# Two queues for the wide weight transfers of a hybrid encoder block: the odd partitions' half issued by GpSimd

## The chip, the cores and the metric

The kernel runs on all 8 cores of one Trainium2 chip. The metric is the device time of one execution in microseconds, that of the slowest core. Each core handles 32 of the 256 positions and reads all weights for itself; the cores don't talk to each other.

## The reference, cut to what matters

One residual block over 256 positions with a model width of 2048, all float32:

```
h    = rmsnorm(x);  P = h @ w_in                    # 2048 x 5136: GLU a, GLU gate, z, xBC, dt
u    = silu(layernorm(depthwise_conv31(a * sigmoid(gate))))
y    = group_rmsnorm((ssd(silu(conv4(xBC)), dt) + D * x_heads) * silu(z))
x    = x + rmsnorm(concat[u, y] @ w_out)            # 2048 x 2048
h    = rmsnorm(x)
x    = x + rmsnorm((silu(h @ w_gate) * (h @ w_up)) @ w_down)   # d_ff = 5632
```

The weights come to about 197 MB for each core, and each of them is used once.

## The kernel before

The weights are streamed through one ring buffer in SBUF, `ring`, of 8 slots (`SLOTS`) of 4096 floats (`STEP`) per partition. The host lays the weights out as units. A unit of the input projection (kinds glu, c, block, z; 20 of them, in `MIX_ORDER`) is one slot wide and comes in one transfer of 128 rows of 16 KB. Behind them come the wide units, which take two slots each: 4 of w_out, 24 of w_ffn (gate and up together, in three passes of 8 units; the last pass is narrower, 6144 floats a row) and 10 of w_down. A wide unit comes in two transfers, one with the even partitions and one with the odd ones, each of 64 rows of up to 32 KB. The stream ends with three single-chunk units (w_last, 1 MB each) and two halves of a last chunk (w_end).

`transfers` is the list of all transfers t in this order (t = 0 to 19 for the input projection, from t = 20 two for each wide unit). Each slot has a semaphore, `part_loaded`, to which a transfer adds 16 when it has landed. SyncE works through the list in the loop at L317: for each transfer it waits until an earlier one has landed (`must_have_landed`: t-4 for wide units, t-3 for the others, so four or three are under way), then until the unit whose slots it overwrites has been multiplied (`must_be_free`, semaphore `multiplied`), and issues it (L325). All of them are in SyncE's one queue.

TensorE takes the units in the same order. `unit` (L755 and on, in the block of `pe`) waits for all parts of a unit before its first product. Lines that matter: L833 the products of column blocks, L887 those of z, L943 `row_product` for w_out and w_down, L1011 gate and up. TensorE also turns rows into columns in between, and waits for ScalarE and VectorE at a few places. GpSimd only fills constants at the start (L335 to L374); its last instruction makes `of_tile`. ScalarE issues two small loads of its own (params, post).

Of the kernel before, what the change touches and what calls it, by code (L numbers as in the profile page):

```python
# [54 lines left out]
WIDE, STEP = 8192, 4096  # L55
UNIT = -1
SLOTS = 8
# [39 lines left out]
def build(nc, x_win, x_own, params, post, w_dt, w_glu, w_c, w_blocks, w_z, w_out, w_ffn, w_down, w_last, w_end, out):  # L97
    ctx = ExitStack()
    with ctx:
        place = {"at": -(-nc.sbuf_base // 64) * 64}  # L100

        def sb(name, shape, at=None):
            size = 4
            for n in shape[1:]:
                size *= n
            size = -(-size // 32) * 32
            here = place["at"] if at is None else at
            if at is None:
                place["at"] += size
            return nc.alloc_sbuf_tensor_at(name, shape, F32, offset=here), here + size  # L110

        def keep(name, shape):
            return sb(name, shape)[0]

        def sem(name):
            return ctx.enter_context(nc.semaphore(name))

        ring = keep("ring", [P, SLOTS * STEP])
# [5 lines left out]
        post_rows, _ = sb("post_rows", [TILES, 2, RW], e)  # L124
        seg_rhs, e = sb("seg_rhs", [P, WH, HEADS, OWN], e)
        gate_buf, _ = sb("gate_buf", [P, NB * BANK], e)
        sq_work, e = sb("sq_work", [P, RW], e)
        glu_row, _ = sb("glu_row", [P, NB * BANK], e)
# [6 lines left out]
        c_prod, _ = sb("c_prod", [P, GROUPS, OWN, TAPS4], rows_at)  # L135
# [35 lines left out]
        turn_by, _ = sb("turn_by", [P, WH, P], turn_at)  # L171
# [22 lines left out]
        ps = ctx.enter_context(nc.psum_tensor("ps", [P, 8, BANK], F32))  # L194

        part_loaded = [sem(f"part_loaded{i}") for i in range(SLOTS)]
        multiplied = sem("multiplied")
        x_loaded = [sem(f"x_loaded{i}") for i in range(WH)]
        dtw_loaded, par_loaded = sem("dtw_loaded"), sem("par_loaded")
# [39 lines left out]
        def pcol(name, i, n=1):  # L239
            return par[:, PAT[name] + i:PAT[name] + i + n]  # L240

        def over(ap, n):

            return ap.unsqueeze(2).to_broadcast([P, ap.shape[1], n])


        stream = [({"glu": w_glu, "c": w_c, "block": w_blocks, "z": w_z}[kind][n], STEP) for kind, n in MIX_ORDER]
# [3 lines left out]
        for w, (_, width), k in zip(w_ffn, PASSES, PASS_K):  # L251
            AT_FFN.append(len(stream))
            stream += [(w[n], k * 2 * TILES * width) for n in range(KC // k)]
# [3 lines left out]
        stream += [(w_end[half], D // 2) for half in range(2)]  # L257


        unit_slots, transfers, lap = [], [], [0] * SLOTS  # L260
        turn = 0
        for n, (src, size) in enumerate(stream):
            wide = size > STEP
            turn += turn % 2 if wide else 0
            parts = []
            for q in range(2 if wide else 1):
                slot = (turn + q) % SLOTS
                lap[slot] += 1
                parts.append((slot, 16 * lap[slot]))
                transfers.append((n, slice(q, P, 2) if wide else slice(0, P), *parts[-1]))  # L270
            unit_slots.append((turn, parts))
            turn += len(parts)

        def must_have_landed(t):

            return t - (FLIGHT + 1 if stream[transfers[t][0]][1] > STEP else FLIGHT)

        def must_be_free(n):

            turn, parts = unit_slots[n]  # L280
            return max([m for m in range(n) if unit_slots[m][0] < turn + len(parts) - SLOTS], default=-1)

        SEG_BANKS = HEADS * OWN // BANK
        ACT_TURNS = (1, 4, 6)
# [27 lines left out]
        @block.sync  # L312
        def _(sp):
            for h in range(WH):
                sp.dma_start(x_rows[:, h, :], x_win[h * P:(h + 1) * P, :]).then_inc(x_loaded[h], 16)
            sp.dma_start(dt_cols[:, :, :], w_dt).then_inc(dtw_loaded, 16)
            for t, (n, rows, slot, landed) in enumerate(transfers):  # L317
                src, size = stream[n]
                at = unit_slots[n][0] % SLOTS * STEP
                if t >= FLIGHT:  # L320
                    _, _, earlier_slot, earlier_landed = transfers[must_have_landed(t)]
                    sp.wait_ge(part_loaded[earlier_slot], earlier_landed)
                if must_be_free(n) >= 0:
                    sp.wait_ge(multiplied, must_be_free(n) + 1)
                sp.dma_start(ring[rows, at:at + size], src[rows, :]).then_inc(part_loaded[slot], 16)  # L325
            sp.wait_ge(out_made, 1)
            sp.dma_start(out, h_row[:, :]).then_inc(stored, 16)
            sp.wait_ge(stored, 16)
# [4 lines left out]
        @block.gpsimd  # L333
        def _(pool):
            pool.memset(eps, EPS).then_inc(eps_set, 1)  # L335
            for table, value in ((ident, 0.0), (later, 1.0), (same_token, 0.0), (seen, 1.0), (delta, 0.0)):
                pool.memset(table[:], value).then_inc(blank, 1)
            pool.memset(dt_w[:, :, :], 0.0).then_inc(dtw_blank, 1)
            pool.memset(ones[:, :], 1.0).then_inc(consts, 1)
            pool.memset(mean_w[:, :], 1.0 / DC).then_inc(consts, 1)  # L340
            pool.memset(x_pad[:, :, 0:TAPS4 - 1], 0.0).then_inc(consts, 1)
            pool.wait_ge(blank, 5)
            pool.affine_select(out=ident[:, :], in_=ident[:, :], compare_op=ALU.not_equal, fill=1.0, base=0,
                               pattern=[[-1, P]], channel_multiplier=1).then_inc(consts, 1)

            pool.affine_select(out=later[:, :], in_=later[:, :], compare_op=ALU.is_gt, fill=0.0, base=0,
                               pattern=[[-1, P]], channel_multiplier=1).then_inc(consts, 1)

            pool.affine_select(out=seen[:, :], in_=seen[:, :], compare_op=ALU.is_ge, fill=0.0, base=P - OWN,
                               pattern=[[1, OWN]], channel_multiplier=-1).then_inc(consts, 1)  # L350

            pool.affine_select(out=delta[:, :], in_=delta[:, :], compare_op=ALU.not_equal, fill=1.0, base=OWN - P,
                               pattern=[[-1, OWN]], channel_multiplier=1).then_inc(consts, 1)

            for j in range(TILES):
                if j:
                    pool.wait_ge(consts, CONSTS - TILES + j)
                pool.affine_select(out=same_token[:, :, :], in_=same_token[:, :, :], compare_op=ALU.not_equal, fill=1.0,
                                   base=-j * OWN, pattern=[[0, TILES], [-1, OWN]], channel_multiplier=1).then_inc(consts, 1)

            pool.wait_ge(dtw_blank, 1)
            pool.wait_ge(dtw_loaded, 16)
            pool.tensor_copy(dt_w[:, :, 0:HEADS], dt_cols[:, :, :]).then_inc(dtw_padded, 1)

            pool.wait_ge(consts, CONSTS)
            pool.wait_ge(par_loaded, 16)
            pool.tensor_tensor(skip[:, :, :], over(pcol("d_skip", 0, HEADS), OWN),
                               delta[:, :].unsqueeze(1).to_broadcast([P, HEADS, OWN]), ALU.mult).then_inc(skip_made, 1)

            pool.wait_ge(own_made, 1)  # L370
            pool.memset(of_tile[:, :, :], 0.0).then_inc(of_tile_made, 1)
            pool.wait_ge(of_tile_made, 1)
            pool.affine_select(out=of_tile[:, :, :], in_=of_tile[:, :, :], compare_op=ALU.not_equal, fill=1.0, base=0,
                               pattern=[[-1, TILES], [0, OWN]], channel_multiplier=1).then_inc(of_tile_made, 1)  # L374

        @block.scalar
        def _(act):
# [109 lines left out]
            def row_squares(n, part, rows):  # L487

                sums, _, _ = row_stat(n)
                width = rows.shape[1]  # L490
                act.activation(sq_work[:, part * width:(part + 1) * width], rows, ACT.Square,  # L491
                               accum_out=sums[:, part:part + 1]).then_inc(sums_squared, 1)

            def row_root(n):
                _, rms, _ = row_stat(n)
                act.wait_ge(sums_joined, n + 1)
                act.activation(rms, ps[:, STAT_BANKS[n], n:n + 1], ACT.Sqrt, bias=eps, scale=1.0 / D).then_inc(rms_made, 1)
# [256 lines left out]
        def _(pe):  # L754
            def unit(n, q=0):  # L755

                turn, parts = unit_slots[n]
                if q == 0:
                    for slot, landed in parts:
                        pe.wait_ge(part_loaded[slot], landed)  # L760
                at, size = turn % SLOTS * STEP, stream[n][1]
                if size <= STEP:
                    return ring[:, at:at + size]
                return ring[:, at + q * size // 2:at + (q + 1) * size // 2]
# [353 lines left out]
```

## Time and profile before

| | |
|---|---|
| median of 3 runs | 601.27 us (600.54 to 601.78) |
| the profiled execution | 601.05 us |
| its span on the slowest core (core 4) | 599.3 us |
| PE, DVE, ACT, POOL busy | 363.9, 65.5, 53.6, 6.1 us |
| read from HBM by a core | 199.60 MB |

The span reaches from the first to the last instruction on the core; the 1.75 us beyond it are start and end of the execution. Busy times are sums over instructions of one engine. The DMA rate counts what the core's 16 DMA engines moved.

### The profile page before, as it was taken

How to read it: one execution, taken by the hardware profiler on the slowest of the kernel's cores; microseconds unless marked ns; L12 is line 12 of the kernel's file. 1: busy time of each engine (PE TensorE's matmuls, PEld its weight loads, DVE VectorE, ACT ScalarE, POOL GpSimd, SP SyncE). 2: the span in 40 equal slices, each digit the busy share in tenths (PEclk: the TensorE clock that was granted, in tenths of full speed). 3: DMA queues.
4: the chain of work that ended last, by engine and by line, in shares of the span. 5: the costliest groups of instructions: out<-in, count | busy, mean ns of one | idle time of the engine just before them, and what ended most of it. 6: DMA issues, size and time to landing. Idle time of an engine off the chain costs nothing.

```text
span 599.3 us, 5697 instructions; the slowest of 8 cores (596.4 to 599.3 us)
## 1 busy us (share of the span) xinstructions
PE 363.9 (61%) x2553; PEld 183.1 (31%) x2553; DVE 65.5 (11%) x124; ACT 53.6 (9%) x108; POOL 6.1 (1%) x26
## 2 busy tenths in 40 slices
PE   2999999999965534454355434446456443553346
PEld 2867568487621101111011101112112222221123
DVE  2241010377300100000000000000000000000001
ACT  3242010221420200000000000000000100000000
POOL 3000000000000000000000000000000000000000
PEclk9999999999977776776767776786776677677768
DMA  8999999999999999999999999999999999999994
GB/s 236 339 325 332 337 334 339 340 336 355 338 343 342 346 346 344 324 352 349 337 350 343 338 348 337 336 344 349 344 341 346 344 348 347 328 344 336 348 315 182
DMA packets 10431, 200.22 MB, mean 334 GB/s; under 512 B 1700, under 2 KB 1956, under 8 KB 2344
## 3 DMA queue, kind: packets, MB, share of 16 engines
q1 hardware_dynamic: 10256, 199.63, 97.8%
q8 instruction: 20, 0.33, 0.2%
q10 hardware_dynamic: 152, 0.24, 0.2%
q14 instruction: 3, 0.02, 0.0%
HBM read 199.60 MB, written 0.26 MB: 333 GB/s over the span
## 4 chain that ended last, share of the span: by engine, by line
DMA 78%; PE 21%; DVE 0%; ACT 0%; issue 0%; DVEq 0%; SPq 0%; ACTq 0%
DMA ring<-in_w_ffn 45%; DMA ring<-in_w_down 20%; PE ps L833 12%; DMA ring<-in_w_out 8%; PE ps L811 5%; DMA ring<-in_w_last 2%; PE ps L775 2%; DMA x_rows<-in_x_win 1%; PE ps L821 1%; DMA ring<-in_w_end 1%; PE ps L785 0%; PE ps L887 0%; DVE xs_t L533 0%; ACT x_t L398 0%; PE ps L848 0%
## 5 line engine op out<-in xcount | busy, mean ns | idle before, releaser
L1011 PE MATMUL ps<-ring,h_t 128*32 128x512 f32 (+1 forms) x768 | 128.7, 837 | 134.0 <-DMA ring<-in_w_ffn 134.0
L1011 PEld LDWEIGHTS ps<-ring,h_t 128*32 128x32 f32 x768 | 35.0, 155 | 225.8 <-issue 224.5
L943 PE MATMUL ps<-ring,hid_t 128*32 128x256 f32 x704 | 61.7, 522 | 67.2 <-DMA ring<-in_w_down 65.3
L833 PE MATMUL ps<-x_t,ring 128*128 128x256 f32 x384 | 84.6, 380 | 0.0
L833 PEld LDWEIGHTS ps<-x_t,ring 128*128 128x128 f32 x384 | 72.6, 190 | 12.5 <-issue 2.9
L943 PEld LDWEIGHTS ps<-ring,hid_t 128*32 128x32 f32 x704 | 31.2, 148 | 97.3 <-issue 89.8
L740 DVE TENSOR_TENSOR hidden<-ps,silu_gate 128x512 f32<-128x512 f32 (+1 forms) x3 | 1.9, 648 | 261.9 <-PE ps L1011 261.9
L811 PE MATMUL ps<-ring,x_t 128*64 128x512 f32 x128 | 28.3, 595 | 0.0
L519 ACT ACTIVATE silu_gate<-ps 128x512 f32<-128x512 f32 (+1 forms) x3 | 1.7, 561 | 240.6 <-PE ps L1011 240.6
L943 PE MATMUL ps<-ring,y_t 128*32 128x512 f32 x64 | 11.0, 850 | 13.2 <-DMA ring<-in_w_out 13.2
L775 PE MATMUL ps<-turn_by,x_rows 128*128 128x128 f32 x64 | 10.1, 336 | 11.0 <-DVE turn_by L543 11.0
L623 DVE SCALAR_TENSOR_TENSOR xs_t<-x_pad,par,xs_t 128x256 f32<-128x256 f32 x24 | 11.6, 485 | 45.8 <-ACT x_pad L422 45.2
L747 DVE TENSOR_TENSOR scaled<-ps,post_g 128x256 f32<-128x256 f32 x2 | 0.8, 425 | 129.1 <-ACT sq_work L491 129.1
L811 PEld LDWEIGHTS ps<-ring,x_t 128*64 128x64 f32 x128 | 8.8, 137 | 17.3 <-issue 17.3
L491 ACT ACTIVATE sq_work<-ps 128x256 f32<-128x256 f32 (+1 forms) x3 | 1.4, 454 | 140.3 <-PE ps L943 140.3
L775 PEld LDWEIGHTS ps<-turn_by,x_rows 128*128 128x128 f32 x64 | 9.9, 250 | 10.9 <-issue 10.9
L596 DVE TENSOR_TENSOR taps_prod<-u_near,par 128x992 f32<-128x992 f32 x8 | 9.5, 1190 | 3.5 <-ACT u_near L448 3.3
L600 DVE TENSOR_REDUCE u<-taps_prod 128x32 f32<-128x992 f32 x8 | 9.5, 1186 | 0.3
L943 PEld LDWEIGHTS ps<-ring,y_t 128*32 128x32 f32 x64 | 2.8, 151 | 20.8 <-issue 20.8
L420 ACT ACTIVATE xs_t<-ps,par 128x256 f32<-128x256 f32 x8 | 4.5, 563 | 44.8 <-PE ps L833 44.8
L887 PE MATMUL ps<-ring,x_t 128*32 128x256 f32 x128 | 7.5, 381 | 0.0
L943 PE MATMUL ps<-ring,u 128*32 128x512 f32 x64 | 7.5, 595 | 0.0
(157 smaller groups left out, 140.2 us busy)
## 6 DMA issues: line engine op xcount, KB each, us to landing
ring<-in_w_ffn SPq DMA_DIRECT2D x32, 2048.0 KB, 24.6
ring<-in_w_down SPq DMA_DIRECT2D x20, 2048.0 KB, 24.5
ring<-in_w_ffn SPq DMA_DIRECT2D x16, 1536.0 KB, 18.2
ring<-in_w_glu SPq DMA_DIRECT2D x8, 2048.0 KB, 19.3
ring<-in_w_out SPq DMA_DIRECT2D x8, 2048.0 KB, 24.4
ring<-in_w_blocks SPq DMA_DIRECT2D x6, 2048.0 KB, 18.8
ring<-in_w_z SPq DMA_DIRECT2D x4, 2048.0 KB, 18.7
ring<-in_w_c SPq DMA_DIRECT2D x2, 2048.0 KB, 18.8
```

What stands on the lines that cost most here:

```text
L420: act.activation(dst, src, ACT.Identity, bias=pcol("xb", i), scale=pcol("xw", i * TAPS4 + TAPS4 - 1)).then_inc(x_first, 1)
L596: dve.tensor_tensor(taps_prod[:, :, :], windows(u_near[:, b, at:at + 1], [1, OWN], [1, TAPS]), pcol("dw_w", b * TAPS, TAPS).unsqueeze(1).t ...
L600: dve.tensor_reduce(u[:, b, :], taps_prod[:, :, :], AXIS_X, ALU.add).then_inc(conv_done, 1)
L623: dve.scalar_tensor_tensor(dst, x_pad[:, m % 2, k:k + WIN], pcol("xw", i * TAPS4 + k), dst, ALU.mult, ALU.add).then_inc(x_tap, 1)
L740: dve.tensor_tensor(hidden[:, i % 2, 0:width], ps[:, pass_banks(i)[1], 0:width], silu_gate[:, i % 2, 0:width], ALU.mult).then_inc(hid_made, 1)
L775: last = pe.matmul(ps[:, q, i * P:(i + 1) * P], x_rows[:, h, (k0 + i) * P:(k0 + i + 1) * P], turn_by[:, h, :], start=True, stop=True)
L811: last = pe.matmul(near_tile(NB * g + b, j), x_t[:, k, WIN - NEAR:WIN], w[:, i, g, b, j, :], start=(k == 0), stop=(k == KC - 1))
L821: last = pe.matmul(near_tile(C_BANK, j)[:, 0:CW], x_t[:, k, WIN - NEAR:WIN], w[:, i, j, :], start=(k == 0), stop=(k == KC - 1))
L833: last = pe.matmul(ps[:, block_bank(m), 0:WIN], w[:, b, k, :], x_t[:, k, :], start=(k == 0), stop=(k == KC - 1))
L887: last = pe.matmul(tile(Z_BANK, j)[:, 0:GPT * GW], x_t[:, k, WIN - OWN:WIN], w[:, i, j * GPT * GW:(j + 1) * GPT * GW], start=(k == 0), sto ...
L943: last = pe.matmul(tile(bank, j)[:, 0:width], chunk, w[:, i, j, b, :], start=(first and i == 0), stop=(final and i == len(chunks) - 1))
L1011: last = pe.matmul(tile(pass_banks(i)[g], j)[:, 0:width], h_t[:, k, :], w[:, g, j, :], start=(k == 0), stop=(k == KC - 1))
```

## The change

The odd partitions' transfers of the wide units are issued by GpSimd, in the same order, behind its constants; they go into GpSimd's own queue. SyncE skips them and issues everything else as before. Both follow the same two rules (`must_have_landed`, `must_be_free`), so four wide transfers are under way over both queues together. The odd transfers get semaphores of their own (`odd_loaded`), and TensorE waits for a unit's semaphores as before. Rows, sizes, order and slots of the transfers stay the same.

```diff
         part_loaded = [sem(f"part_loaded{i}") for i in range(SLOTS)]
+        odd_loaded = [sem(f"odd_loaded{i}") for i in range(SLOTS)]
...
-        unit_slots, transfers, lap = [], [], [0] * SLOTS
+        unit_slots, transfers = [], []
+        lap = {signal.num: 0 for signal in part_loaded + odd_loaded}
...
             for q in range(2 if wide else 1):
-                slot = (turn + q) % SLOTS
-                lap[slot] += 1
-                parts.append((slot, 16 * lap[slot]))
+                signal = (odd_loaded if q else part_loaded)[(turn + q) % SLOTS]
+                lap[signal.num] += 1
+                parts.append((signal, 16 * lap[signal.num]))
...
+        def by_pool(t):
+
+            n, rows, _, _ = transfers[t]
+            return rows.step == 2 and rows.start == 1
...
-            for t, (n, rows, slot, landed) in enumerate(transfers):
+            for t, (n, rows, signal, landed) in enumerate(transfers):
+                if by_pool(t):
+                    continue
                 src, size = stream[n]
                 at = unit_slots[n][0] % SLOTS * STEP
                 if t >= FLIGHT:
-                    _, _, earlier_slot, earlier_landed = transfers[must_have_landed(t)]
-                    sp.wait_ge(part_loaded[earlier_slot], earlier_landed)
+                    _, _, earlier, earlier_landed = transfers[must_have_landed(t)]
+                    sp.wait_ge(earlier, earlier_landed)
                 if must_be_free(n) >= 0:
                     sp.wait_ge(multiplied, must_be_free(n) + 1)
-                sp.dma_start(ring[rows, at:at + size], src[rows, :]).then_inc(part_loaded[slot], 16)
+                sp.dma_start(ring[rows, at:at + size], src[rows, :]).then_inc(signal, 16)
...
+            for t, (n, rows, signal, landed) in enumerate(transfers):
+                if not by_pool(t):
+                    continue
+                src, size = stream[n]
+                at = unit_slots[n][0] % SLOTS * STEP
+                _, _, earlier, earlier_landed = transfers[must_have_landed(t)]
+                pool.wait_ge(earlier, earlier_landed)
+                if must_be_free(n) >= 0:
+                    pool.wait_ge(multiplied, must_be_free(n) + 1)
+                pool.dma_start(ring[rows, at:at + size], src[rows, :]).then_inc(signal, 16)
...
                 if q == 0:
-                    for slot, landed in parts:
-                        pe.wait_ge(part_loaded[slot], landed)
+                    for signal, landed in parts:
+                        pe.wait_ge(signal, landed)
```

## Rows read from the trace of the kernel before

**Rows 1.** The page's first line: span, and the spans of all cores.
```profile
span 599.3 us, 5697 instructions; the slowest of 8 cores (596.4 to 599.3 us)
```

**Rows 2.** The page's 40 slices of 15 us: busy tenths of DMA, rate.
```profile
DMA  8999999999999999999999999999999999999994
GB/s 236 339 325 332 337 334 339 340 336 355 338 343 342 346 346 344 324 352 349 337 350 343 338 348 337 336 344 349 344 341 346 344 348 347 328 344 336 348 315 182
```

**Rows 3.** The page's queue table: packets, MB, share of 16 engines' span.
```profile
q1 hardware_dynamic: 10256, 199.63, 97.8%
```

**Rows 4.** Stages: length, busy of PE, PEld, DVE, ACT, POOL, clock, DMA, GB/s.
```profile
60.00:100.00 40.00, 40.00 (x184) 26.77 (x183) 5.51 (x12) 4.59 (x11) 0.00 (x0) 1.00 1.00 337
180.00:580.00 400.00, 192.65 (x1419) 65.94 (x1410) 4.89 (x9) 8.07 (x15) 0.00 (x0) 0.72 1.00 342
300.00:340.00 40.00, 20.51 (x112) 5.57 (x116) 0.00 (x0) 0.60 (x1) 0.00 (x0) 0.67 1.01 347
540.00:580.00 40.00, 17.05 (x196) 8.77 (x192) 0.00 (x0) 0.00 (x0) 0.00 (x0) 0.74 0.99 338
577.00:594.00 17.00, 9.07 (x132) 4.54 (x128) 0.12 (x1) 0.47 (x2) 0.00 (x0) 0.80 0.74 271
```

**Rows 5.** The chain of waits in order of time: start, us, what.
```profile
136.16 23.45 DMA ring<-in_w_out
...
588.92 4.95 DMA ring<-in_w_end
```

**Rows 6.** The page's DMA issues: count, KB each, median us to landing.
```profile
ring<-in_w_ffn SPq DMA_DIRECT2D x32, 2048.0 KB, 24.6
ring<-in_w_down SPq DMA_DIRECT2D x20, 2048.0 KB, 24.5
ring<-in_w_ffn SPq DMA_DIRECT2D x16, 1536.0 KB, 18.2
ring<-in_w_out SPq DMA_DIRECT2D x8, 2048.0 KB, 24.4
...
out_rows<-h_row SPq DMA_DIRECT2D x1, 256.0 KB, 2.0
```

**Rows 7.** SyncE's issues, 110 to 143 us: start, us; one with its landing.
```profile
115.97 0.33 SPq L325 DMA_DIRECT2D ring<-in_w_z  x1
...
ring<-in_w_z SPq DMA_DIRECT2D x1, 2048.0 KB, 18.2
...
127.88 0.47 SPq L325 DMA_DIRECT2D ring<-in_w_out  x1
...
140.90 0.47 SPq L325 DMA_DIRECT2D ring<-in_w_out  x1
```

**Rows 8.** SyncE's waits: us in total, times, longest.
```profile
SPq L325 <- DMA ring<-in_w_ffn: 244.3, 48, 7.0
```

**Rows 9.** GpSimd's last instruction in the timeline: start, us.
```profile
25.10 0.30 POOL L373 TENSOR_SCALAR_AFFINE_SELECT of_tile<-of_tile 4x128 f32<-4x128 f32 x1
```

**Rows 10.** SyncE's first issue, and the rate in 0 to 6 us, 40 slices.
```profile
0.81 0.85 SPq L315 DMA_DIRECT2D x_rows<-in_x_win  x2
...
GB/s 0 0 0 0 0 0 0 0 0 0 0 0 109 0 0 0 437 55 164 218 218 211 273 121 156 235 418 363 332 387 344 332 332 242 235 363 133 78 223 211
```

**Rows 11.** TensorE's timeline, 100 to 240 us: start, us, idle before and releaser.
```profile
144.85 7.07 PE L833 MATMUL ps<-x_t,ring 128*128 128x256 f32 x32
...
177.28 5.20 PE L943 MATMUL ps<-ring,y_t 128*32 128x512 f32 x32 [5.97 <-DMA ring<-in_w_out]
...
202.06 6.45 PE L1011 MATMUL ps<-ring,h_t 128*32 128x512 f32 x32 [1.08 <-DMA ring<-in_w_ffn]
```

**Rows 12.** SyncE's issues, 570 to 584 us: the first and last w_last.
```profile
570.77 0.34 SPq L325 DMA_DIRECT2D ring<-in_w_last  x1
...
583.19 0.33 SPq L325 DMA_DIRECT2D ring<-in_w_last  x1
```

**Rows 13.** The rate in 560 to 600 us, 40 slices of 1 us.
```profile
GB/s 229 328 360 393 295 426 262 360 360 426 295 360 328 295 410 287 303 295 303 287 270 377 336 221 180 254 393 418 377 307 242 274 57 12 0 0 0 88 174 0
```

## Prediction

> **What bounds the kernel now.** I read the spans first: the eight cores end within 596.4 to 599.3 us [rows 1], so none stands apart and the page of core 4 speaks for all. Next the 40 slices: DMA is in its top tenth in every slice but the first and the last [rows 2]. The queue table says whose transfers these are: 97.8% of the 16 engines' span is the one queue of SyncE [rows 3]. The table by stage shows how even that is: in the stretches of 40 us from 60 us to 580 us the DMA share is 0.99 to 1.01 and the rate 337 to 347 GB/s; 180 to 580 us as a whole has 342 GB/s and PE busy 192.65 of 400 us [rows 4]. The reader should see that the narrow transfers (128 rows of 16 KB, 337 GB/s in 60 to 100 us) and the wide ones (64 rows of 32 KB, 342 GB/s) differ by 1.5% only: the rate hardly depends on how a unit is cut. The chain agrees: up to 136.11 us it runs through PE, but there DMA was full as well [rows 2]; from 136.16 to 593.87 us it goes from landing to landing of ring [rows 5]. So bytes over rate set the time, and the change matters only if it (a) alters the rate, (b) lets the 16 engines run dry, or (c) adds work before the first or behind the last landing.
>
> **The change, part by part.** W0 to W3 are the units of w_out, D8 and D9 the last two wide units of w_down; t counts the transfers, and t=17 to 19 are the last two z units and the last block unit. The wide units are 4 of w_out, 24 of w_ffn and 10 of w_down: 38 odd parts leave SyncE's queue for GpSimd's, and 38 even ones stay. That is 60 transfers of 2,048 KB and 16 of 1,536 KB [rows 6], 151 MB, which at 342 GB/s is 441 us.
>
> *Issue.* SyncE gives up 38 issues of 0.47 us [rows 7], 18 us of its queue. It waits for landings almost all of the time (244.3 us on w_ffn alone, [rows 8]), and four transfers of 6.1 us are under way when it issues: 0 us gained. GpSimd's last instruction of before ends at 25.40 us [rows 9], and its first odd transfer isn't due before 127.9 us, so nothing is queued behind its waits. Its price per issue isn't shown. Lower bound 0.33 us (SyncE's cheapest, [rows 7]); upper bound 2.0 us, the whole of the store of 256 KB, issue to landing [rows 6]. I take 1 us, nearest to what SyncE's first bytes need [rows 10]. A queue of two parts at half the rate each has 12.2 us of work left when a part lands, so an issue is hidden up to about 12 us: 0 us.
>
> *Latency.* No row has a transfer of GpSimd. From SyncE, x_rows is issued at 0.81 us and the first bytes are moving at 1.8 us [rows 10], so 1 us; the store of 256 KB needs 2.0 us in all [rows 6]. Both are below 12.2 us: 0 us.
>
> *The change-over at w_out.* Here the order of arrival changes. Before, W0 odd left at 127.88 us, when t=17 had landed, and queued behind t=18 (issued at 115.97 us, 18.2 us to landing), the block unit, whose landing released W1 odd at 140.90 us, and W0 even [rows 7]. Afterwards W0 odd leaves at the same moment but is alone in its queue. If the 16 engines share evenly between two queues, W0 odd takes half of the rate for 12.5 us, up to about 140.5 us. t=18 lands then too, not at 134.2 us, and the block unit at 147, not 140.9 us. PE takes up that block unit at 144.85 us [rows 11]: it waits 2 us. What is late next: W1 odd, released by the block unit, goes beside W0 even; both land at 159.2 us. From there GpSimd's queue runs one unit ahead of SyncE's, and each unit is complete one part (6.1 us) later than before: W2 at 183.4 instead of 177.3 us. Nothing is lost by it as long as the engines stay full, because the odd part of the next unit has landed by then. The 2 us on PE end in its wait of 5.97 us before W2 [rows 11].
>
> *Slots.* GpSimd now asks for a slot half a unit earlier against PE: when unit n is complete, it issues the odd part of n+3, which needs unit n-1 multiplied. Unit n-1 came 12.2 us before and PE needs 6.45 us for one [rows 11]; 5.7 us are spare. At the start the odd part of W3 waits some 2 us for block unit 5, with W2 odd under way: 0 us.
>
> *The tail.* It alone isn't free of risk. Before, the three w_last transfers left one behind each landing, 6 us apart, the first at 570.77 and the last at 583.19 us [rows 12]. With GpSimd one part ahead, D9 odd lands at 577 and D9 even at 583 us, and only then do the second and third w_last leave, with 1 MB (3.1 us) ahead of them instead of 2 MB. Latency of 1 to 2 us fits in; engines that ran ahead idle a little. In 577 to 594 us the DMA share is already only 0.74 [rows 4]. Bounds 0 and 2.0 us (the whole time of the store); nearest to the 1 us of the first bytes, from which most is covered: I take 0.5 us.
>
> *Rate with two queues.* Not shown by before, and the largest unknown. The stretches go from 338 to 347 GB/s [rows 4]. If 342 became 347, the 441 us would lose 6.4 us; if it became 338, they would gain 5.2 us. Single slices of 1 us reach 393 to 426 GB/s [rows 13], so the engines can move more than they get, and something outside the core's queue holds the mean. I take 342 again: 0 us. The Trainium skill, "DMA: Bandwidth & Descriptors", section "Issuing engines are not separate DMA queues", says that transfers of all issuing engines run on the same 16 DMA engines and that issuing on several saves only issue time; by it too this term is 0 us. No row of before has two busy queues to test it.
>
> **Sum.** 599.3 us span and 1.75 us around it, 601.05 us; + 0 (issue) + 0 (latency, slots, change-over) + 0.5 (tail) + 0 (rate) = 601.55 us. The median of the runs is 601.27, 0.22 above this execution: 601.8 us.
>
> **Rivals.**
> *1, slower: the software queue drags.* If GpSimd's transfers move less evenly over the 16 engines than SyncE's, each landing waits for the slowest, and both parts are needed for a unit. For it: the margin over the full rate is in the queue only (12.2 us per part), and a steady loss isn't made up by depth. Against: full slices at 342 GB/s while the engines can do 393 and more, a reserve of 15% before an engine limits. It decides once the mean falls by 0.3% (1 GB/s, 1.3 us of 441). At 338 GB/s: 607 us; at twice that loss 612 us. The Trainium skill's same page, section "Latency and other measured facts", reports DMA engines 7 and 15 as usually slower and puts it, as a guess, to the descriptors that GpSimd keeps in SBUF; that would be this rival, and no row of before shows it.
>
> *2, faster: two queues keep the memory busier.* With two rings an engine has two rows at hand. For it: slices of 393 to 426 GB/s [rows 13], and one of 324 in the page [rows 2]. Against: narrow and wide cuts give the same rate to 2%, and all stretches lie within 338 to 347. At 347 GB/s: 595.4 us.
>
> *3, slower: engines run dry at the change-over or in the tail.* If GpSimd's waits let its queue empty with SyncE's short, 1 to 3 us are lost at 140 us and at 583 us: 603 to 605 us. For it: the 0.74 share of the tail. Against: the 12.2 and 5.7 us of cover.
>
> **How the numbers follow.** A measurement of this kernel can tell about 0.2% (1.2 us) from no change, so "same" is 600.1 to 602.5 us. No change 0.45 (forecast, own range 600.1 to 602.8); rival 1 0.24; rival 2 0.20; rival 3 0.11. Of the forecast's 0.45 about 0.03 lies just over the bound for the tail's upper end, and of rival 2 some 0.02 and of rivals 1 and 3 some 0.03 are too small to be told: faster 0.18, same 0.47, slower 0.35. The range takes in rival 2 whole (595.4) and rival 1 to one and a half times the price of 338 GB/s (609): 595.4 to 609.0 us; some 0.15 stays outside.
>
> **What would show it.** A second queue with about 75.5 MB and the first with 124 MB; DMA share still 0.99 to 1.01 and 340 to 345 GB/s from 180 to 580 us; SyncE's even transfers still about 24.5 us to landing; even and odd parts landing in pairs 12.2 us apart, the odd ones of the next unit beside the even ones; the block unit multiplied some 2 us late near 145 us; w_last issued second and third together near 583 us; no new wait of PE on an odd part alone. The prediction is wrong if the mean rate moves by more than 1 GB/s, if GpSimd's issues take over 12 us each, or if the share dips under 0.98 anywhere between 60 and 577 us.

## The result and the profile after

The changed kernel took 606.32 us (median of 6 runs), the kernel before on the same chip 600.81 us: a ratio of 1.0091, with a 95% interval of 1.0076 to 1.0107. That is 5.5 us slower. It lies inside the range (595.4 to 609.0 us), but the likeliest case, no change, didn't come; it came out slower, by the mechanism of the third rival. (One of the 6 runs was slow, at 618.29 us, with the cores of one die at a lower clock; the ratio leaves it out.)

The page of core 0, the slowest: first line, 40 slices (DMA's busy tenths, rate) and queues. They answer to [rows 1 to 3].

```profile
span 604.4 us, 5697 instructions; the slowest of 8 cores (599.1 to 604.4 us)
...
DMA  8999999999999999999999999999999999999974
GB/s 226 321 342 337 344 340 337 342 354 338 339 344 338 343 344 345 343 349 338 338 338 344 347 337 346 336 343 344 338 344 339 344 338 342 339 341 335 345 249 161
...
q1 hardware_dynamic: 7216, 124.13, 61.0%
q0 software_dynamic: 3040, 75.50, 36.2%
```

Both queues carry what was forecast, 124.13 and 75.50 MB. DMA is full in the slices as before, up to the last two, which have fallen from 315 and 182 GB/s [rows 2] to 249 and 161. The cores stand further apart, 599.1 to 604.4 us, against 596.4 to 599.3 us [rows 1]. The stages (length, busy time of PE, PEld, DVE, ACT, POOL, PEclk, DMA share, GB/s), for [rows 4]:

```profile
180.00:580.00 400.00, 198.66 (x1427) 61.78 (x1427) 4.89 (x9) 8.07 (x15) 17.95 (x33) 0.71 1.00 341
...
540.00:580.00 40.00, 19.59 (x220) 8.98 (x212) 0.00 (x0) 0.00 (x0) 1.08 (x2) 0.73 0.99 338
577.00:594.00 17.00, 8.82 (x108) 3.84 (x100) 0.00 (x0) 0.00 (x0) 0.00 (x0) 0.80 0.75 244
```

The body of the kernel, 180 to 580 us, runs at 341 instead of 342 GB/s and stays full. In 577 to 594 us the share is no lower than before (0.75 against 0.74), but the rate is, 244 against 271 GB/s, and this window now closes before the last byte has come: it hides what the tail lost. The issues by tile (count, KB, median us to landing), for [rows 6]:

```profile
ring<-in_w_ffn POOLq DMA_DIRECT2D x16, 2048.0 KB, 24.2
ring<-in_w_ffn SPq DMA_DIRECT2D x16, 2048.0 KB, 24.4
ring<-in_w_down POOLq DMA_DIRECT2D x10, 2048.0 KB, 24.1
ring<-in_w_down SPq DMA_DIRECT2D x10, 2048.0 KB, 24.4
```

A transfer from GpSimd's queue takes as long as one from SyncE's, and as long as before (24.5). So the reader should look at the ends of the stream, not at its body. GpSimd's issues (start, us, idle before and releaser), at the change-over and the last one:

```profile
128.59 0.71 POOL L394 DMA_DIRECT2D ring<-in_w_out  x1 [103.07 <-DMA ring<-in_w_z]
147.70 1.08 POOL L394 DMA_DIRECT2D ring<-in_w_out  x2 [18.39 <-DMA ring<-in_w_blocks]
165.54 0.54 POOL L394 DMA_DIRECT2D ring<-in_w_out  x1 [16.77 <-DMA ring<-in_w_out]
...
559.87 0.54 POOL L394 DMA_DIRECT2D ring<-in_w_down  x1 [11.96 <-DMA ring<-in_w_down]
```

SyncE's issues at the change-over, and from the last wide one to w_end (start, us):

```profile
138.02 0.47 SPq L334 DMA_DIRECT2D ring<-in_w_out  x1
...
155.42 0.47 SPq L334 DMA_DIRECT2D ring<-in_w_out  x1
...
167.72 0.47 SPq L334 DMA_DIRECT2D ring<-in_w_out  x1
...
559.88 0.47 SPq L334 DMA_DIRECT2D ring<-in_w_down  x1
...
572.14 0.34 SPq L334 DMA_DIRECT2D ring<-in_w_last  x1
...
583.62 0.80 SPq L334 DMA_DIRECT2D ring<-in_w_last  x2
...
590.81 0.33 SPq L334 DMA_DIRECT2D ring<-in_w_end  x1
```

TensorE at the block unit, at W2 and at the end, for [rows 11]:

```profile
147.44 7.17 PE L853 MATMUL ps<-x_t,ring 128*128 128x256 f32 x32 [2.31 <-DMA ring<-in_w_blocks]
...
180.01 5.15 PE L963 MATMUL ps<-ring,y_t 128*32 128x512 f32 x32 [6.00 <-DMA ring<-in_w_out]
...
596.00 3.59 PE L963 MATMUL ps<-ring,hid_t 128*32 128x256 f32 x32 [4.09 <-DMA ring<-in_w_last]
```

The tail in 40 slices of 1 us from 560 us on (DMA's busy tenths, rate), for [rows 13]:

```profile
DMA  8998998989998989997966221279899898971000
GB/s 295 328 459 295 360 360 295 393 295 393 360 360 262 360 328 360 311 344 229 352 246 295 123 115 49 49 254 401 229 279 254 238 352 344 389 320 49 20 0 0
```

And its landings (count, KB, us from issue to landing): the w_last issued at 583.62 us, and the w_end issued at 590.81 us:

```profile
ring<-in_w_last SPq DMA_DIRECT2D x1, 1024.0 KB, 7.2
...
ring<-in_w_end SPq DMA_DIRECT2D x1, 512.0 KB, 7.5
```

The last byte lands at 590.81 + 7.5 = 598.3 us. Before, it was 588.92 + 4.95 = 593.87 us [rows 5]. These 4.4 us are nearly all of the 5.0 us between the two spans (604.35 and 599.34 us). D9, the last wide unit, is whole 0.4 us later than before (583.6 against 583.17 us, when its landing released the last w_last [rows 12]); the other 4.0 us come behind it. What differs is the queue there. Before, three w_last left at 570.77, 577.07 and 583.19 us [rows 12], the second of them here:

```profile
577.07 0.33 SPq L325 DMA_DIRECT2D ring<-in_w_last  x1
```

Now the first leaves at 572.14 us and the two others together at 583.62 us, since both halves of D9 land together (they left at 559.87 and 559.88 us). In the slices the engines fall from nine tenths to two and one between 582 and 585 us: most of them had nothing queued.

The other cores agree. From the landing of D9 to the last landing it was 10.4 to 11.9 us on the eight cores before, and is 12.5 to 15.2 us now; the means are 10.9 and 13.7 us.

Why so much, with 1 MB (3 us) of w_last ahead? Two things add up in the trace, which records when each of the 16 engines has completed its share of a transfer.

First, the engines aren't level. From the first completion to the last it was 8.2 us for D9 odd on core 4 before, and 6.7 us for either half of D9 on core 0 now. The landing that releases the next transfer is the slowest engine's. The fastest had completed even its share of the w_last at 579.7 us, and so was without work for 3.9 us when the next left at 583.62 us.

Second, the engines don't start at once. On this core it took 2.7 us from that issue until ten or more of the 16 moved data again, and the slices rise at 586 us only. Here the cores differ: on cores 0, 2, 5 and 7 this time is 2.4 to 2.9 us, and 14.6 to 15.2 us pass from D9 to the last landing; on the other four it is 1.0 to 1.2 us, and 12.5 to 13.0 us pass. The first four are the four slowest cores. Their spread at D9, 5.6 to 8.1 us, doesn't set them apart from the others (5.1 to 7.4 us). Why the start takes longer on them isn't shown.

### The profile page after: what moved, and what is told of

It is laid out like the page before. It is cut to its first block, busy times and chain, and to the rows that moved or that the text cites. A ratio compares the mean times of both kernels' runs of the same rounds, so it can differ in the third digit from the quotient of the medians.

```text
span 604.4 us, 5697 instructions; the slowest of 8 cores (599.1 to 604.4 us)
## 1 busy us (share of the span) xinstructions
PE 369.1 (61%) x2553; PEld 177.8 (29%) x2553; DVE 65.4 (11%) x124; ACT 53.6 (9%) x108; POOL 26.4 (4%) x64
## 3 DMA queue, kind: packets, MB, share of 16 engines
q1 hardware_dynamic: 7216, 124.13, 61.0%
q0 software_dynamic: 3040, 75.50, 36.2%
## 4 chain that ended last, share of the span: by engine, by line
DMA 98%; PE 1%; SPq 0%; issue 0%; DVE 0%; ACT 0%; DVEq 0%
DMA ring<-in_w_ffn 45%; DMA ring<-in_w_down 20%; DMA ring<-in_w_blocks 12%; DMA ring<-in_w_out 9%; DMA ring<-in_w_z 7%; DMA ring<-in_w_c 3%; DMA ring<-in_w_last 2%; PE ps L963 1%; SPq L322 0%; DVE h_row L771 0%; ACT sq_work L511 0%; SPq L323 0%; PE ps L972 0%; SPq L334 0%; ACT stat L517 0%
## 5 line engine op out<-in xcount | busy, mean ns | idle before, releaser
L1031 PE MATMUL ps<-ring,h_t 128*32 128x512 f32 (+1 forms) x768 | 131.8, 855 | 129.9 <-DMA ring<-in_w_ffn 129.1
L963 PE MATMUL ps<-ring,hid_t 128*32 128x256 f32 x704 | 63.7, 539 | 68.5 <-DMA ring<-in_w_down 64.4
L1031 PEld LDWEIGHTS ps<-ring,h_t 128*32 128x32 f32 x768 | 31.5, 158 | 227.9 <-DMA ring<-in_w_ffn 145.4
L853 PEld LDWEIGHTS ps<-x_t,ring 128*128 128x128 f32 x384 | 72.5, 190 | 15.2 <-issue 2.9
L394 POOL DMA_DIRECT2D ring<-in_w_ffn x24 | 13.1, 546 | 264.5 <-DMA ring<-in_w_ffn 241.4
L795 PE MATMUL ps<-turn_by,x_rows 128*128 128x128 f32 x64 | 9.3, 317 | 11.9 <-DVE turn_by L563 11.9
L795 PEld LDWEIGHTS ps<-turn_by,x_rows 128*128 128x128 f32 x64 | 9.1, 232 | 11.9 <-issue 11.9
L394 POOL DMA_DIRECT2D ring<-in_w_down x10 | 5.4, 538 | 111.3 <-DMA ring<-in_w_down 94.0
## 6 DMA issues: line engine op xcount, KB each, us to landing
ring<-in_w_ffn POOLq DMA_DIRECT2D x16, 2048.0 KB, 24.2
ring<-in_w_ffn SPq DMA_DIRECT2D x16, 2048.0 KB, 24.4
ring<-in_w_down SPq DMA_DIRECT2D x10, 2048.0 KB, 24.4
```

The costliest lines, as they stand in the source:

```text
L394: pool.dma_start(ring[rows, at:at + size], src[rows, :]).then_inc(signal, 16)
L795: last = pe.matmul(ps[:, q, i * P:(i + 1) * P], x_rows[:, h, (k0 + i) * P:(k0 + i + 1) * P], turn_by[:, h, :], start=True, stop=True)
L853: last = pe.matmul(ps[:, block_bank(m), 0:WIN], w[:, b, k, :], x_t[:, k, :], start=(k == 0), stop=(k == KC - 1))
L963: last = pe.matmul(tile(bank, j)[:, 0:width], chunk, w[:, i, j, b, :], start=(first and i == 0), stop=(final and i == len(chunks) - 1))
L1031: last = pe.matmul(tile(pass_banks(i)[g], j)[:, 0:width], h_t[:, k, :], w[:, g, j, :], start=(k == 0), stop=(k == KC - 1))
```

## Experiments

Each ran in five rounds beside the kernel before, in two groups of four on one chip each; the ratios are to the kernel before on the same chip. The changed kernel wasn't run again in either group, so differences to its 1.0091 are differences of two ratios, good to some 0.2%.

**tail_by_sync.** The last two wide units wholly by SyncE:

```diff
-            return rows.step == 2 and rows.start == 1
+            return rows.step == 2 and rows.start == 1 and n < AT_DOWN + DOWN_FULL - 2
...
-                signal = (odd_loaded if q else part_loaded)[(turn + q) % SLOTS]
+                signal = (odd_loaded if q and n < AT_DOWN + DOWN_FULL - 2 else part_loaded)[(turn + q) % SLOTS]
```

> The changed kernel with one edit: the odd parts of the last two wide units of w_down (D8, D9) are issued by SyncE again. Theory T1 (the loss sits in the tail: with both parts of D9 landing together, the second and third w_last leave together behind them, and engines that are up to 8 us ahead of the slowest run dry for about 4.4 us): w_last leaves in steps of about 6 us again, last landing near 594 us instead of 598.3 us, total 3 to 4.5 us below the changed kernel, that is 0.3% or less above the kernel before. Theory T2 (the queue that GpSimd writes is slower throughout): 36 of 38 odd parts are still GpSimd's, so the time stays within 0.5 us of the changed kernel, about 0.9% above the kernel before.

Measured: ratio 1.0017 (1.0004 to 1.0030). Of the changed kernel's 0.91% only 0.17% is left, though 36 of 38 odd parts are still GpSimd's. The page's first line, DMA in 560 to 600 us, and the issues of the second and third w_last (this core runs some 5 us ahead):

```profile
span 594.6 us, 5697 instructions; the slowest of 8 cores (592.0 to 594.6 us)
...
DMA  9799599799493989989899168775100015000000
...
571.76 0.33 SPq L334 DMA_DIRECT2D ring<-in_w_last  x1
...
577.95 0.33 SPq L334 DMA_DIRECT2D ring<-in_w_last  x1
```

The issues are 6.2 us apart again, and the dry stretch of several slices is gone; single thin slices remain, the thinnest at 582 us. From D9 to the last landing it is 10.1 to 11.7 us, as in the kernel before. The tail is worth 0.74%, 4.4 us, which is what the two last landings differ by. T1 holds, T2 as the main cause doesn't.

**tail_deeper.** The changed kernel, with w_last and w_end released two transfers earlier:

```diff
         def must_have_landed(t):
 
+            if transfers[t][0] >= AT_DOWN + DOWN_FULL:
+                return t - 5
             return t - (FLIGHT + 1 if stream[transfers[t][0]][1] > STEP else FLIGHT)
```

> The changed kernel with one edit: the transfers of w_last and w_end wait for the landing five transfers back, not three. The second w_last then leaves with D8 even's landing near 572 us instead of behind D9 even at 583.6 us, and the third beside it. T1: the dry stretch of 4.4 us near 583 us goes, 3 to 5 us below the changed kernel, within 0.3% of the kernel before or slightly below it. T2: no more than 0.5 us below the changed kernel.

Measured: ratio 1.0025 (1.0013 to 1.0037), so 0.66% or 3.9 us below the changed kernel, with both halves of every wide unit in the two queues. The same views:

```profile
span 596.2 us, 5697 instructions; the slowest of 8 cores (592.8 to 596.2 us)
...
DMA  9999699989898898979999899754220000510000
...
568.08 1.78 SPq L336 DMA_DIRECT2D ring<-in_w_last  x2
```

Two w_last leave from 568.08 us on, before D9 has landed, and DMA stays at seven tenths or more from 565 to 586 us. This takes the dry stretch away by depth alone.

**before_late_last.** The reverse: the kernel before, one queue, with the second w_last held back for D9 odd:

```diff
         def must_have_landed(t):
 
+            if transfers[t][0] == AT_DOWN + DOWN_FULL + 1:
+                return t - 2
             return t - (FLIGHT + 1 if stream[transfers[t][0]][1] > STEP else FLIGHT)
```

> The kernel before, one queue of SyncE, with one edit: the second w_last waits for the landing of D9 odd, not of D9 even, so that it leaves beside the third one, as in the changed kernel. T1: the same loss without any second queue, 3 to 4.5 us above the kernel before (0.5% to 0.75%). T2: no change, within 0.2% of the kernel before.

Measured: ratio 1.0059 (1.0036 to 1.0083), 3.5 us. The same views, with the issue of the second and third w_last:

```profile
span 600.4 us, 5697 instructions; the slowest of 8 cores (589.9 to 600.4 us)
...
DMA  9999999997978786400001899898899700000024
...
579.54 0.80 SPq L327 DMA_DIRECT2D ring<-in_w_last  x2
```

Here the engines are all but empty from 577 to 582 us, without GpSimd having any part in it, and 11.3 to 14.8 us pass from D9 to the last landing. So the late issue of one transfer of 1 MB makes most of the loss by itself (3.5 us, within 2.1 and 5.0).

**before_deeper.** The edit of tail_deeper on the kernel before.

> The kernel before with one edit: w_last and w_end wait for the landing five transfers back, not three; one queue throughout. It tells whether the deeper tail only gives back what the change lost, or gains by itself. T1: the engines of the kernel before had three w_last under way behind D9 and were dry for some 1 to 2 us in the tail; the edit gives 0 to 1.5 us, 0 to 0.25%. If it gains 4 us or more, the gain of the deeper tail on the changed kernel was no repair of the change.

Measured: ratio 1.0016 (1.0003 to 1.0029). The deeper tail gains nothing where the tail was fed; no part of the 0 to 1.5 us that I allowed for came, and it comes out 0.16% slower. Its gain on the changed kernel was therefore a repair, and some of the 0.25% left in tail_deeper may be the price of the depth.

**all_by_gpsimd.** Everything from w_out on in GpSimd's queue:

```diff
-            return rows.step == 2 and rows.start == 1
+            return n >= AT_OUT
...
-                signal = (odd_loaded if q else part_loaded)[(turn + q) % SLOTS]
+                signal = (odd_loaded if n >= AT_OUT else part_loaded)[(turn + q) % SLOTS]
```

> The changed kernel with everything from w_out on (both parts, w_last and w_end too) issued by GpSimd, in the order of the kernel before: one queue at a time, but the software one. T1 (tail, from two queues): as the kernel before, within 0.2%; at most 1 us more from the issue of 0.54 instead of 0.47 us. T2 (software queue is slower): at least as slow as the changed kernel, 0.9% to 1.8% above the kernel before, since twice as many bytes go through it.

Measured: ratio 1.0090 (1.0071 to 1.0110). By the number alone T2 would have won. The profile says otherwise: two stages, then GpSimd's issues and the block unit on TensorE:

```profile
140.00:180.00 40.00, 29.20 (x152) 18.35 (x148) 9.68 (x21) 8.24 (x14) 3.21 (x6) 0.79 0.84 272
180.00:570.00 390.00, 194.78 (x1473) 66.72 (x1469) 6.26 (x13) 10.16 (x19) 36.63 (x69) 0.72 1.00 346
...
145.31 0.54 POOL L394 DMA_DIRECT2D ring<-in_w_out  x1 [14.95 <-DMA ring<-in_w_z]
155.55 1.60 POOL L394 DMA_DIRECT2D ring<-in_w_out  x3 [9.71 <-DMA ring<-in_w_blocks]
172.71 1.07 POOL L394 DMA_DIRECT2D ring<-in_w_out  x2 [15.56 <-PE ps L853]
...
155.30 9.50 PE L853 MATMUL ps<-x_t,ring 128*128 128x256 f32 x32 [5.45 <-DMA ring<-in_w_blocks]
```

From 180 to 570 us the weights come through the software queue alone (155 MB of it in the whole run) at 346 GB/s, no less than the neighbours' 344 and 345. The loss is in 140 to 180 us: DMA share 0.84, so 6.4 us without work on this core, the slowest (0.84 to 0.96 on the eight). W0 sat in a queue of its own and shared the engines with the last narrow units, and the block unit came at 155.30 us (144.85 us before, [rows 11]). GpSimd's next issue waited for exactly that landing (155.55 us), and the one behind it, at 172.71 us, for the slot of that unit. This is the change-over that I had priced at nothing for the changed kernel, at more than twice the dose: there, only W0 odd went ahead; here both parts of W0 and most of the first part of W1 did. The tail was fed: w_last left 6 us apart. That this stretch makes the 0.90% is read from the profile; no run takes it away by itself.

**odd_from_ffn.** As tail_by_sync, but GpSimd begins with w_ffn, not w_out (the condition in both places also has AT_FFN[0] <= n).

> The changed kernel with GpSimd only for the odd parts from w_ffn on and up to D7 (w_out, D8 and D9 by SyncE alone): two queues in the middle only. If the 0.17% left with SyncE's tail comes from the change-over at w_out (first odd part overtaking the last narrow units), this is within 0.1% of the kernel before. If it comes from two busy queues at all (a mean rate 0.3% lower), it stays at 0.15% to 0.2% above.

Measured: ratio 1.0024 (1.0011 to 1.0037). The 0.17% didn't go away with the change-over at w_out. That idea fell; but before_deeper, with one queue, stands at 1.0016 as well, so I can't give this rest a cause. The other idea, two busy queues at a rate 0.3% lower, isn't shown by it either. It is at the edge of what can be told.

**gpsimd_from_ffn.** As all_by_gpsimd, with AT_FFN[0] in place of AT_OUT.

> As all_by_gpsimd (one software queue at a time, both parts and the end), but from w_ffn on, not from w_out on. The run before it lost 6 us of engine time in 140 to 180 us, where the last narrow units shared with four parts of w_out and the slots came free late. With the change-over at w_ffn no narrow unit is overtaken and PE has slack: DMA share 0.98 or more throughout 140 to 220 us, total within 0.2% of the kernel before, or down to 0.4% below it if the higher rate of that run (346 GB/s in 180 to 570 us) is the queue's. If the software queue costs by itself, 0.5% or more above.

Measured: ratio 1.0052 (1.0032 to 1.0071), a miss. Stages and TensorE:

```profile
140.00:180.00 40.00, 33.06 (x294) 20.19 (x294) 12.72 (x26) 10.91 (x19) 1.25 (x2) 0.91 1.01 348
180.00:220.00 40.00, 15.83 (x96) 4.88 (x92) 2.95 (x6) 3.21 (x7) 3.21 (x6) 0.66 0.96 324
...
201.47 6.52 PE L963 MATMUL ps<-ring,y_t 128*32 128x512 f32 x32 [19.36 <-DMA ring<-in_w_out]
```

The dry time has moved along with the change-over: DMA share 1.01 in 140 to 180 us and 0.96 in 180 to 220 us. TensorE waited 19.36 us for the last unit of w_out, which shared the engines with w_ffn and came at 201.47 us; slots came free late behind it. "PE has slack" was wrong, because a whole unit is overtaken, not a part. The share of 0.96 is 1.6 us, and the loss is 3.1 us. So about half of it stays without a cause, and the mark that I had set for a queue that costs by itself, 0.5% or more, was reached. Against such a cost stand the 346 GB/s of all_by_gpsimd.

**gpsimd_ffn_deeper.** The same with the deeper tail.

> gpsimd_from_ffn with the deeper tail (w_last and w_end wait for the landing five back). Up to 1 us below gpsimd_from_ffn: its engines end closer together (2 to 5 us from first to last of a transfer), so the depth of three w_last covers most already. The best candidate for a version below the kernel before, 0 to 0.5% below.

Measured: ratio 1.0062 (1.0039 to 1.0084); not told from the one before. I had expected it at 0 to 0.5% below the kernel before, a miss. None of the eight beats the kernel before.

## Why the prediction was right or wrong

*What bounds the kernel:* right. Bytes over rate; the body went from 342 to 341 GB/s.

*Issue:* right at nothing. 0.54 us each on GpSimd, inside 0.33 to 2.0; the 1 us taken was too high.

*Latency:* right for the body, 24.2 us to landing from GpSimd and 24.4 us from SyncE. The 1 us to the first bytes, taken from the start of the kernel, was too short for the tail, as said there.

*Change-over at w_out:* the first half was right. W0 odd left at 128.59 us, the block unit was overtaken, and TensorE waited 2.31 us for it (2 forecast). The second half was wrong: "From there GpSimd's queue runs one unit ahead". W0 even landed at 155.4 and W1 odd at 165.3 us, not both at 159.2 us. W3 odd left at 165.54 and W3 even at 167.72 us, some 2 us apart and not a part of 6.1 us; W2 was multiplied at 180.01, not 183.4 us; at the end D9's halves left at 559.87 and 559.88 us. I had let the two queues share evenly from the moment of issue. My reading is that the engines ahead had already done much of W0 even: the first of them had completed the block unit at 139.95 us, the last at 147.40 us. No run tests it.

*Slots:* right in the body, nothing lost there.

*Tail:* this step failed, and it is nearly the whole error. I gave 0.5 us with bounds of 0 and 2.0. The last landings are 4.4 us apart, 4.0 us of them behind D9, and the experiments say 4.4 us (tail_by_sync) and 3.9 us (tail_deeper). The issue order was foreseen: second and third w_last together near 583 us, behind 1 MB. I compared that 1 MB, 3.1 us, with a latency of 1 to 2 us, as if all engines reached it at once. Both sides of this were off. The fastest engine was done 6.7 us before the slowest at D9, so 3.9 us without work when the next transfer left, and it then took 2.7 us until ten engines moved data. The forecast 0.5 us left out the first and had the second at 1 us. How much each of the two is worth isn't separated by any run; between the cores, the longer start goes with a tail longer by some 2 us. The reason given for the order was wrong (D9 odd early), and it didn't matter: with D9 odd early or with both halves together, SyncE's wait on D9 even holds back two transfers. Behind the last landing another 0.6 us went (6.1 us to the end of the span, 5.5 before), as the last four w_last and w_end steps met TensorE in one lump (3.59 us from 596.00 us).

*Rate with two queues:* the forecast of no change was nearly right. 341 against 342 GB/s would be 1.3 us of 441; what the experiments leave is 0.17% to 0.25%, before_deeper with one queue stands at 0.16% as well, and no cause of it is shown.

*Rivals.* The first, a dragging software queue, is refuted as the cause of the 0.91%: 346 GB/s with all of the wide bytes in it, and 0.17% with 36 of 38 odd parts in it. The Trainium skill ("DMA: Bandwidth & Descriptors", section "Latency and other measured facts") puts it, as a guess, to GpSimd's descriptors that DMA engines 7 and 15 are usually slower; at 346 GB/s no loss of that kind shows here, and which engines lag these traces don't tell. That page's rule, in "Issuing engines are not separate DMA queues", that transfers of all issuers share the same 16 engines fits: 24.2 and 24.4 us to landing, side by side, at 341 GB/s in all. The second, more rate, didn't come. The third is what happened, at the tail and not at 140 us; its 603 to 605 us fell short by 1.3 us since the tail was mis-sized, and it had 0.11 of the chances. The 0.74 share of the tail [rows 4] was a hint to weigh more: engines stood without work there already.

## What to carry to other kernels

When the release rule of a stream counts transfers, the cover it gives is bytes: look where the transfers become small, and compare the bytes queued behind the landing waited for with the spread between the engines and the time to the first bytes together, not with a latency alone. Splitting one ordered queue into two makes landings come in pairs and lets the new queue overtake the old at the change-over; both thin out the queue at the ends, while the body shows nothing. A time alone can name the wrong culprit: all_by_gpsimd was as slow as the change, with the cause in another stage.

## What the runs showed that I had not expected

The engines drift apart as the stream goes on, and a dry stretch sets them level again. In the kernel before, the time from the first to the last of the 16 completions of a part is 5.8 us for parts that land in 200 to 250 us and 7.8 us from 550 us on (means over the eight cores). In all_by_gpsimd it is 1.6 and 4.3 us. At D9 odd that looks like a more level queue, 2.9 to 5.3 us on the eight cores against 7.0 to 8.9 us. But the growth is no smaller, 2.7 against 2.0 us; the lower figure starts behind the dry stretch of 140 to 180 us, where the engines ran out of work and began again together. So these runs don't show that the software queue keeps the engines closer, and levelness gained nothing where every stretch was full. Why the engines drift apart isn't shown.
